# A hybrid decoder layer on eight cores: one PSUM ring, state summands kept in PSUM, merged ScalarE copies, and a rearranged ConvFFN

## The chip, the cores and the metric

The kernel runs on all 8 cores of one Trainium2 chip, the same program on each. A core has TensorE (PE, matmuls), VectorE (DVE), ScalarE (ACT), GpSimd (POOL) and SyncE (SP, which here only issues transfers); PEld is TensorE's loading of the stationary operand. Matmuls write PSUM, which has 8 banks of 512 fp32 columns on each of 128 partitions; VectorE and ScalarE read it, GpSimd does not. The time is the device time of the slowest core in microseconds (us). The traced execution is that of core 3, the slowest of the profiled execution.

## The reference

```python
def rwkv7_step(S, inp):
    r, w, k, v, a, b = inp
    sa = jnp.einsum('bhij,bhj->bhi', S, a)
    S = S * w[:, :, None, :] + sa[..., None] * b[:, :, None, :] + v[..., None] * k[:, :, None, :]
    y = jnp.einsum('bhij,bhj->bhi', S, r)
    return S, y

def conv_ffn(u, w_up, conv_w, conv_b, w_down):
    hid = u @ w_up
    hid = (hid * conv_w[0] + shift_right(hid, 1) * conv_w[1]
           + shift_right(hid, 2) * conv_w[2] + conv_b)
    gate, val = jnp.split(hid, 2, axis=-1)
    return (jax.nn.silu(gate) * val) @ w_down

# one layer; h is (2, 16 + 8192, 1024): 16 meta tokens ahead of the sequence
u = rms_norm(h, norm1_w); p = u @ w_in
y_rwkv = rwkv7_mixer(p[..., :RWKV_IN], ...)     # 8 heads of 64, scan over all tokens, group norm, gate
y_attn = swa_mixer(p[..., RWKV_IN:], ...)       # 8 query heads, 2 key heads, window 128, meta keys, sinks
h = h + jnp.concatenate([y_rwkv, y_attn], -1) @ w_out
h = h + conv_ffn(rms_norm(h, norm2_w), ...)     # hidden size 2816, twice: gate and value
```

## The kernel before

Each core takes one batch row and 2048 of its tokens, and recomputes the recurrent state over what lies ahead: 65 chunks of 128 tokens. There is no communication between cores. Every engine's program is written out as a list, so the order on an engine is the order of the code; semaphores join the engines. Three passes follow one another, each ended by a meeting of all engines.

**RWKV.** The superblocks `SBS` are 12 of four chunks, one of one chunk (48) and 8 of two chunks. The first 12 only carry the state; the last 9 are "full" and give outputs. `STEPS` gives each pair of chunks 11 steps, and spreads the 20 `prep` pieces of the next superblock over the steps of this one: rows are normalised and turned (pieces 0 to 2), projected (pieces 3 to 11, `proj_of`: two blocks of eight matmuls per piece), and scaled by decays (pieces 10 to 19, VectorE and POOL on 512 columns at a time). In `delta`, step 0 and 1 turn four operands to token order (`tk`, copied by ScalarE one by one, L814), steps 1 and 2 form products of the chunk with itself (`NL`, `AR`, `Rk`), and steps 3 to 8 invert a triangular matrix by levels: `L2` and `N2` are squares, each copied by ScalarE (L819, L824), and `T` is added to the inverse `TT` by VectorE (L968) with all 64 columns of each head at each level. Step 9 applies it (`TA`, `Ul`, L827, L828), step 10 gives the transition matrix `Mc`.

The state of a pair runs one pair later, in `state`, at steps 0 to 3 (two halves of 64 tokens for each chunk): the summands `A` of both halves go to a bank pair, ScalarE copies them to `Ap` (L841), each half multiplies `Mc` with the state (`S`, a bank of its own), and VectorE adds `Ap` (L996). In full superblocks, `ya` (from this chunk) is copied by ScalarE (L845), and `yb` (from the state) is added to it by VectorE (L1000); `norm_out` does the group norm two and three steps on.

PSUM banks are handed out by a `Ring`: `take` gives the next bank in turn, and makes TensorE wait for whoever read that bank last; `take2` gives an aligned pair. RWKV has a ring of all 8 banks (`ringR`).

**Attention** over 18 chunks has `ringP` (2 banks, projections, norms, output), `ringT` (2 banks, transposes), one pair for the scores and one for the values. `scores(ch, 1)` waits for the exponential of `scores(ch, 0)` (L1248). Five steps per chunk: scores 0, scores 1, output projection of the chunk before in two halves, values.

**FFN.** Four quarters `qi` of 512 tokens, 22 column blocks `fc`, each with a gate and a value half: up-projection on TensorE (`up`, 16 matmuls of 512 columns, L1673), first tap with bias on ScalarE (`tap`, L1732), second and third tap on VectorE (`conv`), silu on ScalarE, product `actT` on VectorE (quarter 0) or POOL (L1826). The convolution reaches two tokens back, so VectorE does columns 1 to 511 and 2 to 511 with long instructions and the first one and two columns with short ones (L1781, L1784) from a halo `hal`. A tap waits for the product two blocks before, because `cA2` and `cB2` hold two blocks. The down-projection of a quarter (`down`, 176 matmuls) comes after block 0 of the next quarter. The rows of the next quarter are squared by ScalarE and normalised by VectorE in blocks 2 and 12 (`SQ_AT`) and turned by TensorE after blocks 3, 4, 13 and 14 (`TR_AT`).

Of the kernel before, what the change touches and what calls it, by code (L numbers as in the profile page):

```python
# [7 lines left out]
BF16 = mybir.dt.bfloat16  # L8
# [118 lines left out]
def build_program():  # L127
# [27 lines left out]
    def alloc(stack):  # L155
# [11 lines left out]
    pcq = pall[:, 2:6, :]  # L167
    pbank = [pall[:, i, :] for i in range(6)]
    pbh = [pall[:, i, :].bitcast(BF16) for i in (6, 7)]
# [45 lines left out]
    B_tok, K_tok, V_tok, Ul = (  # L215
        [[sb("%s%d%d" % (nm, p, c), [128, 512], BF16) for c in range(2)] for p in range(2)]
        for nm in ("B_tok", "K_tok", "V_tok", "Ul"))
    Mc = [[sb("Mc%d%d" % (p, c), [128, 2, 256], BF16) for c in range(2)] for p in range(2)]
    Ap = [sb("Ap%d" % c, [128, 2, 256]) for c in range(2)]

    A_tok, TA, W1 = ([sb("%s%d" % (nm, c), [128, 512], BF16) for c in range(2)] for nm in ("A_tok", "TA", "W1"))
# [4 lines left out]
    TT = [[sb("TT%d%d" % (c, i), [128, 2, 256], BF16) for i in range(2)] for c in range(2)]  # L226
# [65 lines left out]
    hal = [sb("hal%d" % i, [128, 88]) for i in range(2)]  # L292
# [15 lines left out]
    cB = [sb("cB%d" % i, [128, 512]) for i in range(2)]  # L308
    print("[mem] FFN pass free bytes/partition:", nc.sbuf_bytes_remaining)
# [52 lines left out]
    p_L2, p_N2, p_T = on("pe_level", 3)  # L362
    l_L, l_N = on("act_level", 2)
    l_T, = on("dve_level", 1)
    p_TA, p_W1, p_Ul, p_M = on("pe_delta", 4)
    e_TA, e_W1, e_Ul = on("act_delta", 3)
    e_M, = on("dve_delta", 1)
    p_A, p_S = on("pe_state", 2)
    e_A, = on("act_state", 1)
    e_S, = on("dve_state", 1)  # L370

    p_G, p_ya, p_yb, p_mu, p_var = on("pe_out", 5)
    e_ya, y_sq, y_ln, y_rs = on("act_out", 4)
    e_G, d_GT, e_y, y_c, y_n, y_a, y_o = on("dve_out", 7)

    ringP = Ring(pbank[0:2])
    ringC = Ring(pbank[2:6], [pcq[:, 0:2, :], pcq[:, 2:4, :]])
    ringT = Ring(pbh)
    ringB = Ring(pbank)
    ringR = Ring([pall[:, i, :] for i in range(8)], [pall[:, i:i + 2, :] for i in (0, 2, 4, 6)])  # L380
    rings = (ringP, ringC, ringT, ringB, ringR)
# [84 lines left out]

    def tok64(c, s):

        return slice(c * 128 + 64 * s, c * 128 + 64 * s + 64)
# [22 lines left out]
    def pass_end(e, q, nm, which):  # L492
        end[nm].done(e.drain(), which)
        for other in ENGS:
            if other != nm:
                q.wait_ge(*end[other][which])

# [7 lines left out]
    def rwkv_pe(e, q):  # L505
# [54 lines left out]
        def blocks(key, left, lcol, right, rcol, psig, freed, fkey):  # L560

            b = ringR.take(q, key, (freed, fkey))
            for h in range(8):
                for s in range(2):
                    ins = e.matmul(b[sub64(s), f64(h) if rcol is f3 else h64(h)], left[(sub64(s),) + lcol(h)], right[(sub64(s),) + rcol(h)],  # L565
# [1474 lines left out]
```

## Time and profile before

| | us |
|---|---|
| median of 3 runs (lowest, highest) | 2673.55 (2673.26, 2676.08) |
| profiled execution, its own time | 2666.74 |
| its span, core 3 (the cores: 2655.4 to 2665.2) | 2665.2 |
| busy: PE, PEld, DVE | 2003.6, 1245.6, 1710.2 |
| busy: ACT, POOL | 1655.5, 689.6 |

The passes lie one after another in the trace, so times are read within a pass. Busy matmuls are pipelined: a busy TensorE is not one at its peak. The clock that TensorE was granted was 0.85 of full speed over the span.

### The profile page before, as it was taken

The numbers are of one execution on the slowest core, as the hardware profiler recorded it, in microseconds if no ns is written. First come the engines' busy times: TensorE is split into PE (matmuls) and PEld (weight loads), VectorE is DVE, ScalarE is ACT, GpSimd is POOL, SyncE is SP. The second block draws the span as 40 slices with busy tenths as digits, with TensorE's granted clock in tenths as the row PEclk, the third lists the DMA queues.
The fourth block names the chain that finished last, engine by engine and source line by source line (L and its number), as shares of the span: only waits on it lengthen the run. The fifth ranks groups of instructions, "written<-read, shape, count | busy, mean of one in ns | idle before, by whom it ended". The sixth has DMA issues, their size and how long they took to land.

```text
span 2665.2 us, 85517 instructions; the slowest of 8 cores (2655.4 to 2665.2 us)
## 1 busy us (share of the span) xinstructions
PE 2003.6 (75%) x35760; PEld 1245.6 (47%) x35760; DVE 1710.2 (64%) x2826; ACT 1655.5 (62%) x3312; POOL 689.6 (26%) x1152
## 2 busy tenths in 40 slices
PE   2677887778777877777777776368784778888897
PEld 1355555555555556655555555234442333333333
DVE  2677667766677667777777777434452673949493
ACT  3787777877788878877777776354441542626141
POOL 0333223331233313322221221023336500212131
PEclk9778888888878988978888787578996899999998
DMA  5010110000110010000000001513328912011101
GB/s 167 33 34 3 35 34 35 19 19 34 35 34 9 29 34 12 19 19 18 18 18 18 18 2 58 133 43 77 84 54 144 162 36 75 20 63 32 56 9 48
DMA packets 56921, 119.53 MB, mean 45 GB/s; under 512 B 6816, under 2 KB 30368, under 8 KB 56544
## 3 DMA queue, kind: packets, MB, share of 16 engines
q1 hardware_dynamic: 26016, 94.15, 10.3%
q0 software_dynamic: 30528, 19.90, 5.8%
q8 instruction: 291, 4.77, 0.7%
q14 instruction: 86, 0.70, 0.1%
HBM read 116.62 MB, written 17.30 MB: 50 GB/s over the span
## 4 chain that ended last, share of the span: by engine, by line
PE 36%; DVE 25%; ACT 21%; issue 12%; DMA 3%; POOL 2%; POOLq 1%; DVEq 0%; SPq 0%; ACTq 0%
PE pall L532 12%; PE pall L1681 6%; PE pall L565 5%; DVE TT L968 2%; ACT xsq L746 2%; PE pall L1226 2%; DVE t L943 2%; PE pall L1295 2%; DVE hd L1778 2%; DVE cB L1778 2%; ACT NL L819 1%; DVE At L941 1%; DVE t L930 1%; POOL wu L1195 1%; ACT NL L824 1%
## 5 line engine op out<-in xcount | busy, mean ns | idle before, releaser
L532 PE MATMUL pall<-uT,w_in_bf 128*128 128x256 bf16 (+2 forms) x1872 | 338.8, 339 | 23.7 <-DVE kbuf L910 21.4
L1673 PE MATMUL pall<-u2T,wu 128*128 128x512 bf16 x1408 | 328.2, 389 | 23.1 <-DVE hal L1776 17.6
L532 PEld LDWEIGHTS pall<-uT,w_in_bf 128*128 128x128 bf16 x1872 | 182.4, 104 | 161.2 <-issue 60.2
L565 PE MATMUL pall<-NL 64*64 64x64 bf16 x9360 | 210.5, 200 | 45.8 <-ACT NL L824 16.3
L565 PEld LDWEIGHTS pall<-NL 64*64 64x64 bf16 x9360 | 186.9, 116 | 112.6 <-issue 110.7
L968 DVE TENSOR_TENSOR TT<-pall,TT 128x512 bf16<-128x512 f32 x325 | 208.4, 681 | 47.3 <-PE pall L565 46.4
L766 ACT ACTIVATE tmp<-pall,pc 128x256 f32<-128x256 f32 (+2 forms) x234 | 132.0, 571 | 153.5 <-PE pall L532 152.2
L1673 PEld LDWEIGHTS pall<-u2T,wu 128*128 128x128 bf16 x1408 | 134.5, 99 | 192.1 <-issue 48.4
L1063 POOL COPY carry<-tmp 128x1 f32<-128x1 f32 x234 | 43.5, 186 | 686.4 <-ACT tmp L766 685.8
L565 PE MATMUL pall<-TT,NL 64*64 64x64 bf16 x5200 | 146.9, 208 | 86.0 <-DVE TT L968 70.5
L819 ACT ACTIVATE NL<-pall 128x512 bf16<-128x512 f32 x325 | 193.0, 605 | 20.1 <-PE pall L565 20.0
L1732 ACT ACTIVATE hd<-pall,cb,cw 128x512 f32<-128x512 f32 x88 | 66.2, 776 | 207.6 <-PE pall L1673 140.9
L1681 PE MATMUL pall<-w_dn_bf,actT 128*128 128x512 bf16 x704 | 159.4, 391 | 34.5 <-DVE cB L1781 14.6
L565 PEld LDWEIGHTS pall<-TT,NL 64*64 64x64 bf16 x5200 | 126.1, 123 | 120.2 <-issue 116.2
L824 ACT ACTIVATE NL<-pall 128x512 bf16<-128x512 f32 x260 | 159.8, 615 | 1.9 <-PE pall L565 1.8
L1094 POOL TENSOR_TENSOR TT<-NL,eye 128x512 bf16<-128x512 bf16 x65 | 74.9, 1153 | 303.5 <-DVE NL L957 303.5
L1087 POOL TENSOR_TENSOR Kt<-kf,ep 128x512 bf16<-128x512 f32 (+2 forms) x84 | 95.1, 1132 | 162.5 <-ACT gC L804 161.9
L543 PE MATMUL pall<-rn,bones 128*128 128x512 f32 (+2 forms) x168 | 109.4, 743 | 29.2 <-ACT rn L787 27.8
L1732 ACT ACTIVATE cA<-pall,cb,cw 128x512 f32<-128x512 f32 x88 | 66.2, 777 | 102.0 <-POOL actT L1826 52.3
L1681 PEld LDWEIGHTS pall<-w_dn_bf,actT 128*128 128x128 bf16 x704 | 70.2, 100 | 123.7 <-issue 45.5
L1826 POOL TENSOR_TENSOR actT<-cB,cA 128x512 bf16<-128x512 f32 x33 | 41.8, 1268 | 329.5 <-ACT cB L1740 262.6
L910 DVE SCALAR_TENSOR_TENSOR kbuf<-pall,pc,tmp 128x256 f32<-128x256 f32 (+2 forms) x120 | 69.1, 581 | 90.1 <-ACT tmp L766 88.7
(238 smaller groups left out, 5012.2 us busy)
## 6 DMA issues: line engine op xcount, KB each, us to landing
xb<-xl SPq DMA_DIRECT2D x65, 512.0 KB, 4.1
hb<-hmid SPq DMA_DIRECT2D x33, 512.0 KB, 3.5
wu<-w_up POOLq DMA_DIRECT2D x176, 64.0 KB, 3.6
xbc<-xl SPq DMA_DIRECT2D x18, 512.0 KB, 7.5
hmid<-xrc SPq DMA_DIRECT2D x17, 512.0 KB, 3.5
out<-hb SPq DMA_DIRECT2D x16, 512.0 KB, 2.7
w_dn_bf<-w_down POOLq DMA_DIRECT2D x22, 256.0 KB, 20.4
kbuf<-w_in SPq DMA_DIRECT2D x4, 896.0 KB, 5.8
```

The costliest lines, as they stand in the source:

```text
L532: ins = e.matmul(b[:, 0:W], w_in[:, dk, cc * 128:(cc + 1) * 128], uT[:, dk, 0:W], start=(dk == 0), stop=(dk == 7))
L543: p_ks.done(e.matmul(b[:, 0:W], bones[:, :], rn[hp % 2][:, 0:W], start=True, stop=True), (t, hp))
L565: ins = e.matmul(b[sub64(s), f64(h) if rcol is f3 else h64(h)], left[(sub64(s),) + lcol(h)], right[(sub64(s),) + rcol(h)], start=True, sto ...
L766: ins = e.activation(out=tmp[z % 2][:, 1:W + 1], in_=ringR["pj", t, cc][:, 0:W], func=AF.Copy, scale=pc[:, MU + cc:MU + cc + 1])
L819: ins = e.activation(out=L_[x][n], in_=two(ringR["L2", ch, lev]), func=AF.Copy)
L824: ins = e.activation(out=N_[x][n], in_=two(ringR["N2", ch, lev]), func=AF.Copy)
L968: ins = e.tensor_tensor(out=TT[x][n][:, :, :], in0=two(ringR["T", ch, lev]), in1=TT[x][o][:, :, :], op=ALU.add)
L1087: d_Kt.done(e.tensor_tensor(out=Kt[p][:, hp, 0:W], in0=kf[hp % 2][:, 0:W], in1=ep[hp % 2][:, 0:W], op=ALU.mult)._wait_ge(*k_kf[t, hp]), (t ...
L1673: ins = e.matmul(bm[:, :], wu[fc][:, dk, wo:wo + 128], u[:, dk, 2:514], start=(dk == 0), stop=(dk == 7))
L1681: ins = e.matmul(b[:, :], actT[:, fc, c4 * 128:(c4 + 1) * 128], w_dn[:, fc, half * 512:(half + 1) * 512], start=(fc == 0), stop=(fc == NFC ...
L1732: ins = e.activation(out=cA2[s][:, :], in_=m[:, :], func=AF.Identity, bias=cb[:, col:col + 1], scale=cw[:, 3 * col:3 * col + 1])
L1778: f_c1.done(e.scalar_tensor_tensor(out=b[:, 1:512], in0=m[:, 0:511], scalar=w1, in1=a[:, 1:512], op0=ALU.mult, op1=ALU.add), (qi, fc, gv))
```

## The change

It does the following.

- One ring of 8 banks in all three passes; `scores`, `values` and the FFN take from it.
- `A` stays in PSUM: each half of the state is accumulated onto it, and VectorE copies the sum. Likewise `yb` is accumulated onto `ya`. `Ap` and its copy go.
- ScalarE copies two 512-column tiles by one instruction: the `tk` copies, `L` and `N` of a level, `TA` and `Ul`. The tiles lie in joint buffers for it (`AB`, `KV`, `TU`).
- The `T` products and sums of level `lev` take only columns 2^(lev+1) to 63 of each head, in place; the last square takes 32 columns (`L32`).
- The order of the steps: the summands of a pair's first chunk and the second half-states move ahead of `delta`, or after the first `prep` piece in full superblocks.
- FFN: columns 0 and 1 of each quarter ("edges") of all 44 half-blocks are gathered by ScalarE (`edge`) and computed once per quarter; `conv` works on columns 2 to 511, both first sums ahead of both second ones. The halo products of quarter 0 of a block share a bank and are copied by ScalarE. Squares, norms and transposes are moved apart, two blocks of the next quarter precede a down-projection, it waits for the last gates one by one, and its first token tile, with the edges, comes last.

```diff
-    ringP = Ring(pbank[0:2])
-    ringC = Ring(pbank[2:6], [pcq[:, 0:2, :], pcq[:, 2:4, :]])
-    ringT = Ring(pbh)
-    ringB = Ring(pbank)
     ringR = Ring([pall[:, i, :] for i in range(8)], [pall[:, i:i + 2, :] for i in (0, 2, 4, 6)])
...
+    def span(lev):
+        return 2 ** (lev + 1), 64
+    def second_early(prev, k):
+        return prev is not None and is_full(prev[0]) and k % 2 == 0 and k < 2 * len(prev[3])
...
-                    blocks(("L2", ch, lev), N_[x][o], f3, L_[x][o], f3, p_L2, l_L, (ch, lev))
                     if lev < 4:
-                        blocks(("N2", ch, lev), L_[x][o], f3, N_[x][o], f3, p_N2, l_N, (ch, lev))
+                        b = ringR.take2(q, ("LN", ch, lev), (l_L, (ch, lev)))
+                        fill(b[:, 1, :], N_[x][o], f3, L_[x][o], f3)
+                        p_L2.done(fill(b[:, 0, :], L_[x][o], f3, N_[x][o], f3), (ch, lev))
+                    else:
+                        blocks(("L2", ch, lev), N_[x][o], f3, L_[x][o], f3, p_L2, l_L, (ch, lev), 0, 32)
...
+        def summands(pr, k):
...
+                b = ringR.take2(q, ("A", ch), (e_S, 2 * ch + 1))
+                for h in range(8):
+                    hp, hf = h // 2, h % 2
+                    for z in range(2):
+                        o = b[sub64(hf), z, h64(hp)]
+                        e.matmul(o, B_tok[par][x][sub64(z), h64(h)], Ul[par][x][sub64(z), h64(h)], start=(hp == 0), stop=False)
+                        ins = e.matmul(o, K_tok[par][x][sub64(z), h64(h)], V_tok[par][x][sub64(z), h64(h)], start=False, stop=False)
+                p_A.done(ins, ch)
+        def half(pr, k):
...
+            q.wait_ge(*e_M[ch])
+            if u > 0:
+                q.wait_ge(*e_S[u - 1])
+            q.wait_ge(*p_A[ch])
+            b = ringR["A", ch]
+            for h in range(8):
+                hp, hf = h // 2, h % 2
+                ins = e.matmul(b[sub64(hf), s, h64(hp)], Mc[par][x][sub64(hf), s, h64(hp)], Sst[u % 3][sub64(hf), h64(hp)], start=False, stop=(hp == 3))
+            p_S.done(ins, u)
...
         for prev, pr, k, pieces in STEPS:
+            if prev is not None and k == 0:
+                summands(prev, k)
+            if prev is not None and k % 2 == 1:
+                state(prev, k)
             if pr is not None:
                 delta(pr, k)
-            if prev is not None:
+            if prev is not None and k % 2 == 0:
+                if k > 0:
+                    summands(prev, k)
                 state(prev, k)
             for args in norm_steps(prev, k):
                 norm_out(*args)
-            for t, i in pieces:
+            if second_early(prev, k) and not pieces:
+                half(prev, k + 1)
+            for n, (t, i) in enumerate(pieces):
...
                 prep(t, i)
+                if second_early(prev, k) and n == 0:
+                    half(prev, k + 1)
...
-                    ins = e.tensor_tensor(out=TT[x][n][:, :, :], in0=two(ringR["T", ch, lev]), in1=TT[x][o][:, :, :], op=ALU.add)
+                    cols = span(lev)
+                    ins = e.tensor_tensor(out=cut(TT[x], *cols), in0=cut(two(ringR["T", ch, lev]), *cols), in1=cut(TT[x], *cols), op=ALU.add)
...
+            e_S.done(e.tensor_copy(out=Sst[(u + 1) % 3][:, :], in_=ringR["A", u // 2][:, k % 2, 0:256])._wait_ge(*p_S[u]), u)
...
         def scores(ch, g):
-            if g == 1:
-                q.wait_ge(*sc_e[ch, 0])
-            elif ch > HALO_CH:
-                q.wait_ge(*sc_e[ch - 1, 1])
+            b = ringR.take2(q, ("sc", ch, g), (sc_e, (ch, g)))
...
-    SQ_AT = {2: (0, 1), 12: (2, 3)}
-    TR_AT = {3: 0, 4: 1, 13: 2, 14: 3}
+    SQ_AT = {3: (0, 1), 12: (2, 3)}
+    NO_AT = {fc + 1: cs for fc, cs in SQ_AT.items()}
+    TR_AT = {6: 0, 7: 1, 15: 2, 16: 3}
+    D_ORDER = (1, 2, 3, 0)
+    F_AHEAD = 2
...
         def down(qi, c4):
             ci = 1 + 4 * qi + c4
+            if c4 == D_ORDER[-1]:
+                q.wait_ge(*f_ea[qi])
...
+                    if c4 == D_ORDER[0] and half == 0 and fc >= NFC - 3:
+                        q.wait_ge(*f_ac(qi, fc))
...
-                q.wait_ge(*f_ac(qi, NFC - 1))
+                q.wait_ge(*f_ac(qi, NFC - 4))
...
+                at = edge[:, col, 4 * qi + 2:4 * qi + 2 + 2 * n].rearrange("p (a t) -> p a t", t=2)
+                f_c0.done(e.activation(out=at, in_=both_ends(m, n), func=AF.Copy), (qi, fc, gv))
...
         def conv(qi, fc):
...
+            for gv in range(2):
+                a, b, m, w = parts(gv)
+                ins = e.scalar_tensor_tensor(out=b[:, 2:512], in0=m[:, 1:511], scalar=cw[:, w + 1:w + 2], in1=a[:, 2:512], op0=ALU.mult, op1=ALU.add)
+                f_c1.done(ins._wait_ge(*f_c0[qi, fc, gv]), (qi, fc, gv))
+            for gv in range(2):
+                a, b, m, w = parts(gv)
+                ins = e.scalar_tensor_tensor(out=a[:, 2:512], in0=m[:, 0:510], scalar=cw[:, w + 2:w + 3], in1=b[:, 2:512], op0=ALU.mult, op1=ALU.add)
+                f_cv.done(ins._wait_ge(*f_c1[qi, fc, gv]), (qi, fc, gv))
...
             if kind == "fc":
+                if fc == NFC - 1:
+                    edge_sums(qi)
                 conv(qi, fc)
+                if fc == NFC - 1:
+                    edge_gate(qi)
```

## Rows read from the trace of the kernel before

**Rows 1.** Busy time by stage: stretch, length, PE PEld DVE ACT POOL, PEclk, DMA.

```profile
98.00:1095.00 997.00, 779.45 (x21356) 553.99 (x21356) 690.29 (x931) 801.78 (x1565) 279.33 (x431) 0.84 0.08 28
1095.00:1696.00 601.00, 439.48 (x10101) 322.61 (x10100) 432.02 (x825) 416.32 (x900) 129.65 (x345) 0.81 0.06 19
1696.00:2062.00 366.00, 250.45 (x1584) 127.56 (x1584) 146.71 (x202) 155.66 (x290) 133.31 (x200) 0.81 0.44 96
2062.00:2665.00 603.00, 502.54 (x2600) 228.37 (x2600) 400.12 (x818) 236.62 (x487) 120.61 (x136) 0.93 0.22 56
```

**Rows 2.** Busy time, as rows 1: a superblock's halves; a full superblock.

```profile
438.90:485.60 46.70, 37.79 (x945) 24.57 (x944) 21.40 (x32) 34.44 (x63) 4.84 (x19) 0.95 0.13 47
485.60:524.90 39.30, 26.55 (x845) 20.06 (x843) 36.97 (x44) 33.38 (x68) 19.13 (x16) 0.79 0.01 3
1340.90:1412.90 72.00, 54.27 (x1215) 39.51 (x1205) 52.70 (x101) 51.42 (x112) 16.03 (x45) 0.81 0.06 18
```

**Rows 3.** Timeline of PE, two RWKV steps: start, length, instruction.

```profile
545.68 3.63 PE L532 MATMUL pall<-uT,w_in_bf 128*128 128x512 bf16 x16
...
550.88 3.63 PE L532 MATMUL pall<-uT,w_in_bf 128*128 128x512 bf16 x16
```

**Rows 4.** Waits, RWKV without outputs: us in total, times, longest.

```profile
DVE S L996 <- ACT Ap L841: 57.4, 46, 3.0
...
PE pall L661 <- ACT V_tok L814: 26.7, 11, 2.9
```

**Rows 5.** Waits, RWKV with outputs.

```profile
DVE rn L1000 <- ACT rn L845: 31.2, 17, 3.6
```

**Rows 6.** Waits, attention.

```profile
PE pall L1255 <- ACT ef L1370: 24.1, 14, 5.4
...
PE pall L1295 <- DVE qf L1428: 3.6, 7, 0.7
```

**Rows 7.** Timeline of PE, FFN: nine up-projection blocks; first and last down-projection.

```profile
2268.01 31.41 PE L1673 MATMUL pall<-u2T,wu 128*128 128x512 bf16 x144
...
2208.13 40.02 PE L1681 MATMUL pall<-w_dn_bf,actT 128*128 128x512 bf16 x176 [7.76 <-DVE actT L1790]
...
2621.12 40.03 PE L1681 MATMUL pall<-w_dn_bf,actT 128*128 128x512 bf16 x176 [12.12 <-POOL actT L1826]
```

**Rows 8.** Instruction groups by form, FFN on DVE: busy us, mean ns.

```profile
L1783 DVE SCALAR_TENSOR_TENSOR cA<-pall,cw,cB 128x510 f32<-128x510 f32 x88 | 65.8, 748 | 9.5 <-DVE cB L1781 0.5
...
L1781 DVE SCALAR_TENSOR_TENSOR cB<-hal,cw,cA 128x1 f32<-128x1 f32 x88 | 39.1, 444 | 0.0
```

**Rows 9.** Waits, FFN.

```profile
PE pall L1657 <- DVE u2tok L1765: 28.1, 6, 8.1
```

**Rows 10.** Instruction groups by form, RWKV on DVE and ACT.

```profile
L968 DVE TENSOR_TENSOR TT<-pall,TT 128x512 bf16<-128x512 f32 x325 | 208.4, 681 | 47.3 <-PE pall L565 46.4
...
L996 DVE TENSOR_TENSOR S<-pall,Ap 128x256 bf16<-128x256 f32 x130 | 54.6, 420 | 82.1 <-ACT Ap L841 57.5 <-PE pall L678 24.5
...
L914 DVE CAST Vt<-albuf 128x256 bf16<-128x256 f32 x32 | 9.4, 294 | 1.1
...
L819 ACT ACTIVATE NL<-pall 128x512 bf16<-128x512 f32 x325 | 193.0, 605 | 20.1 <-PE pall L565 20.0
...
L741 ACT ACTIVATE uT<-pall 128x1024 bf16<-128x1024 bf16 x33 | 34.1, 1034 | 10.5 <-PE pall L515 9.6
```

**Rows 11.** Timeline of ACT and POOL, quarter 3 of the FFN.

```profile
2600.11 1.45 ACT L1732 ACTIVATE cA<-pall,cb,cw 128x512 f32<-128x512 f32 x2 [2.21 <-POOL actT L1826]
...
2601.45 0.62 ACT L1740 ACTIVATE hd<-hd 128x512 f32<-128x512 f32 x1
...
2602.92 1.27 POOL L1826 TENSOR_TENSOR actT<-hd 128x512 bf16<-128x512 f32 x1 [2.90 <-DVE hd L1784]
```

**Rows 12.** Timeline of ACT, quarter 0: first taps of two blocks.

```profile
2197.39 0.78 ACT L1732 ACTIVATE hd<-pall,cb,cw 128x512 f32<-128x512 f32 x1 [3.23 <-DVE hal L1776]
...
2202.72 0.78 ACT L1732 ACTIVATE cA<-pall,cb,cw 128x512 f32<-128x512 f32 x1 [3.24 <-DVE actT L1790]
```

## What was predicted

> **What bounds the kernel now.** I read the busy time by stage first [rows 1]. The kernel is four programs in a row: RWKV over twelve superblocks of four chunks (98 to 1095 us), RWKV with outputs (to 1696), attention (to 2062) and FFN (to 2665). In no stage is an engine full: TensorE is busy for 78%, 73%, 68% and 83% of them. So each stage has to be opened.
>
> One superblock of four chunks is 86.0 us, the sum of the first two rows of [rows 2], and it has two faces. In the half with the projections (46.7 us) TensorE is busy for 37.8 us; its last seven steps come 5.20 us apart, projection block to projection block [rows 3], and I found no idle gap there, so in those 36 us only less TensorE work would help. The first four steps, some 10 us, are a chain through ScalarE's copies. In the other half (39.3 us) VectorE is busy for 37.0: it is the bound. In the superblocks with outputs (72.0 us) no engine passes 54.3 us: the chain jumps between all three.
>
> Then the waits. In the first RWKV stage VectorE waits 57.4 us for `Ap`, the ScalarE copy of the state's summands, and TensorE 26.7 us to get the bank for them, which `V_tok`'s copy still holds [rows 4]. With outputs, VectorE waits 31.2 us, 17 times, for the ScalarE copy of `ya` [rows 5]. In attention TensorE waits 24.1 us at the second group's scores for the exponential of the first, which sits in the one score buffer, and some us for the two-bank ring [rows 6].
>
> In the FFN a block of up-projections is 3.49 us of TensorE (31.41 / 9) and a quarter's down-projections are 40.0 us [rows 7], so a quarter needs 22 x 3.49 + 40.0 = 116.8 us. From the start of the first to that of the last down-projection it takes (2621.12 - 2208.13) / 3 = 137.7. The difference is VectorE, whose convolution spends a 444 ns instruction on one column, twice per block [rows 8], and TensorE waiting 28.1 us for normalised rows [rows 9] and 12.1 us for the last gate [rows 7].
>
> **The change, part by part.** The sum is made against the profiled execution, 2666.7 us (span 2665.2); the median of the runs shown is 2673.6, 6.8 above, and I add that back at the end.
>
> *Copies merged by twos.* Per chunk ScalarE loses two `tk` copies, four level copies, one of `TA` and `Ul`, and `Ap`; with outputs also `ya`. A 512-column copy is 0.605 us and a 1024-column one 1.034 [rows 10], so a merged pair costs 0.18 us less by means; the copies overlap in a row, so I take a third of that, 0.06 x 7 = 0.4 us a chunk. `Ap` and `ya` are a whole copy each. The price is latency: the merged copy starts only after both products, one product (about 0.4 us) later than the first copy did. That is covered as long as ScalarE is the one behind; the consumer sits a step later.
>
> The Trainium skill (ScalarE: Activation LUTs, "What ACT_TABLE_LOAD costs") says that back-to-back ACTIVATEs overlap by about 93 ns of their 186 ns of fixed time, so each one merged away is worth 0.09 us. By it the seven would be 0.65 us a chunk; the row's difference between the two widths, 0.43 us for 512 columns, agrees with its 0.833 ns per column.
>
> *Triangular levels.* TensorE issues as many matmuls as before, so I give it nothing. VectorE's sums shrink from 512 columns to 496, 480, 448, 384 and 256, together 496 columns less per chunk; by (681 - 420) ns for 256 columns [rows 10] that is 0.51 us a chunk. In the VectorE-bound half with two chunks this is 1.0 us off the path.
>
> *The state.* The sum 128x256 from PSUM with `Ap` (420 ns) becomes a plain copy. No row has an fp32 copy out of PSUM. Below: the cast of the same size from SBUF, 294 ns [rows 10], would give 0.13 us; above: no gain. I take no gain, since the nearest row reads PSUM as well.
>
> The Trainium skill (VectorE: DVE Perf Modes, "Why PSUM operands drop a tier") speaks against a gain here: an fp32 operand in PSUM leaves VectorE at one element per cycle, so dropping the second operand buys nothing. By it this term is 0, by the cast's row it would be 0.13 us x 130 = 17 us of VectorE.
>
> *What it costs.* The bank pair of `A` is now held from the products until the second half-state has been copied, some 8 banks of the ring later. The reordering (second half ahead of the next step, or after its first piece) makes that just fit; the next products and transposes in TensorE's queue stand behind the take of that pair and wait for VectorE's copy. From below 0; from above the longest wait for `Ap` now, 3.0 us [rows 4], per chunk.
>
> Sum for RWKV. First stage, per superblock: VectorE-bound half 1.0 from the levels and 0.3 of its waits; first four steps of the other half 1.0 from `Ap` and the earlier bank; TensorE-bound steps 0. That is 2.3 us in 86.0, and 997 / 86.0 = 11.6 of them: **27 us**. With outputs, per 72.0 us: 1.0 from the levels, 0.5 of ScalarE's chain, 1.8 of the 3.7 us (2 x 31.2 / 17) that VectorE waits for `ya`: 3.3 x 8.4 = **28 us**. Where the stall goes: the group norm behind `ya` starts earlier, and its Ln/Exp are then late next.
>
> *Attention.* With eight banks the second scores no longer wait for the first exponential, and no projection waits for a pair of banks: 24.1 + 3.6 us [rows 6]. TensorE's queue runs on into the output projection of the chunk before and then meets the wait for the weighted scores, so I keep two thirds: **18 us**.
>
> *FFN.* VectorE loses four small instructions per block and the halo copies; what replaces them is six sums over 88 columns, one silu and one product per quarter, beside the last block, and they are needed only by the token tile that the new order takes last. Two loops remain. (a) Quarters 1 to 3: taps 1.45, silu 0.62, POOL's gate 1.27 [rows 11], with hand-offs of some 0.15 together 3.49 us, for the next taps wait for the gate two blocks back. That is TensorE's own 3.49. So TensorE bounds, barely; the new end copies on ScalarE could add up to 0.2 a block (13 us in all). From the first to the last down-projection: 3 x 40.0 + 64 blocks x 3.49 (two blocks now go ahead, so 64, not 65) + 8 transposes x 0.45 (an estimate) + 11 us left of waits = 358, against 413.0: 55 us. (b) Quarter 0, gate on VectorE: taps come 5.33 us apart [rows 12]; the two one-column steps lie in that loop, 0.9 us by their mean, so 4.4, still above TensorE's. 22 x 0.9 = 20, less 3.5 for the block that now goes ahead: 17. Together **72 us**.
>
> Sum: 27 + 28 + 18 + 72 = 145, so 2666.7 - 145 = 2521.7; on the scale of the median 2528.
>
> **The rivals.** *1. The held pair eats RWKV's gain.* For: TensorE takes banks in order, and now waits for VectorE, the fuller engine, where it waited for ScalarE. Against: VectorE no longer waits for `Ap`. FFN and half of attention stay: 2673.6 - 81 = 2592.
>
> *2. The waits come back in full.* The three RWKV waits add to 57.4 + 26.7 + 31.2 = 115 us in place of 55: 2673.6 - 115 - 18 - 72 = 2468. Against: in the VectorE-bound half a wait removed turns only into the next one.
>
> *3. The FFN stays in its loop.* If end copies and hand-offs hold the block period at 3.95 instead of 3.49, 64 x 0.46 = 29 us are lost: 2557.
>
> *4. Slower.* The place: TensorE's take of the bank pair behind `A`, once for each of 65 chunks. The price per chunk from which it decides: 145 / 65 = 2.2 us over what is counted. At the bound of 3.0 us for each and with no RWKV gain, 2673.6 - 90 + 195 = 2779. Against: the copy it waits for is 0.42 us and nothing new stands ahead of it on VectorE.
>
> **How the numbers follow.** The likeliest, 2528 (its own range 2490 to 2570), has 0.55; rival 1 0.17, rival 2 0.13, rival 3 0.10, rival 4 0.05. The range 2455 to 2605 reaches to rivals 1 to 3 and leaves out rival 4 and the tails of 1 and 2, about 0.15. 0.2% of the median, 5.3 us, is about what a measurement of this kernel can tell from no change. All cases but the fourth are far beyond it: faster 0.94, same 0.02, slower 0.04.
>
> **What would show it.** FFN: starts of down-projections about 119 us apart in place of 137.7, blocks of 3.5 us with TensorE never idle; if they are 3.9 or more, rival 3. RWKV: steps with projections still 5.2 us apart, the VectorE-bound half near 38 us, no wait of VectorE for ScalarE at the state. A wait of TensorE for the state's copy of a us or more per chunk, at the transposes or products, is rival 1 or 4. Attention: no wait of TensorE for the exponential at the scores, a longer one ahead of the values. Wrong altogether is the forecast if the FFN's end is not at least 50 us nearer to its start.

## The result and the profile after

The changed kernel takes 2588 us (2587.8 and 2588.7; the ratio to the kernel before is 0.9677, 95% interval 0.9653 to 0.9701). So it is 86 us faster, where 145 were forecast: inside the range of 2455 to 2605, but at the number of rival 1 (2592) and not near 2528. That it lies inside is luck in part: the range was made wide enough to reach to the rivals, and the forecast for RWKV missed in its sign. Two further executions, disturbed on one die, are left out.

Where the 59 us are missing is told best by stages. A mark is the GpSimd copy `gC` that ends a superblock's preparation (L1082 before, L1138 after). The table gives, as means over the eight cores of one profiled execution: eleven superblocks between the marks of the first and the last four-chunk superblock, the one-chunk superblock, the eight full ones, attention from the last mark to the FFN's first up-projection, and the FFN to the end of its last down-projection. Kernels e1 to e12 are the experiments below.

| us | first 11 | one chunk | full 8 | attention | FFN |
|---|---|---|---|---|---|
| before | 932.2 | 58.7 | 540.3 | 444.2 | 583.3 |
| after | 921.8 | 63.1 | 557.9 | 423.7 | 509.6 |
| e1 outputs behind delta | 922.1 | 62.9 | 550.6 | 424.3 | 509.0 |
| e2 summands behind delta | 921.7 | 62.8 | 548.1 | 426.1 | 509.5 |
| e3 both | 922.3 | 62.8 | 547.8 | 424.0 | 515.5 |
| e4 RWKV of before | 933.2 | 58.7 | 540.7 | 426.1 | 513.6 |
| e5 copies unmerged | 929.6 | 63.8 | 555.3 | 426.6 | 509.5 |
| e6 wide sums | 920.2 | 63.1 | 556.5 | 425.5 | 510.0 |
| e7 `Ap` copied | 939.2 | 61.7 | 548.7 | 426.1 | 510.0 |
| e8 e1 and `ya` copied | 924.3 | 63.3 | 550.6 | 428.5 | 509.0 |
| e9 full: `Ap`, old order | 924.6 | 63.3 | 544.5 | 422.7 | 509.4 |
| e10 all: `Ap`, old order | 939.8 | 61.3 | 540.9 | 425.1 | 510.6 |
| e11 FFN's old stages | 923.4 | 63.2 | 555.4 | 426.7 | 526.8 |
| e12 one score at a time | 923.5 | 63.1 | 556.7 | 437.6 | 509.5 |

e11 and e12 leave RWKV as in the changed kernel, so the three rows tell how well an RWKV stage repeats: within 2.5 us. Differences below 4 us mean nothing there. Attention is the same program from "after" to e11, and those twelve rows lie from 422.7 to 428.5, 6 us apart. In e3 and e4 two cores each took 528 to 535 us in the FFN, which raises those two means.

FFN (-73.7) and attention (-20.5) came as forecast (-72, -18). RWKV did not: -10.4, +4.4 and +17.6 make +11.6 where -55 stood. The busy times between the same marks, first of the kernel before (core 3), then of the changed one (core 7): stretch, length, PE PEld DVE ACT POOL, granted clock, DMA.

```profile
97.60:1029.40 931.80, 727.41 (x19464) 508.63 (x19464) 645.12 (x833) 744.79 (x1423) 264.17 (x386) 0.84 0.08 28
1029.40:1087.80 58.40, 46.90 (x1743) 40.97 (x1743) 40.00 (x86) 51.74 (x129) 15.40 (x47) 0.94 0.05 13
1087.80:1627.80 540.00, 403.21 (x8994) 298.34 (x8988) 393.59 (x759) 393.80 (x862) 127.06 (x344) 0.82 0.07 23
```

```profile
97.60:1022.20 924.60, 724.81 (x19464) 504.43 (x19464) 620.11 (x834) 698.73 (x1078) 265.57 (x386) 0.82 0.08 28
1022.20:1085.60 63.40, 49.26 (x1752) 43.73 (x1754) 39.26 (x88) 47.87 (x96) 15.31 (x46) 0.84 0.04 12
1085.60:1646.10 560.50, 411.56 (x8980) 306.53 (x8978) 384.52 (x757) 369.31 (x727) 127.64 (x345) 0.79 0.07 22
```

VectorE and ScalarE lost work as meant: ScalarE 46 us in the first stretch and 24 in the full one. The stages hardly shortened with them. The waits tell where the time went. First the superblocks without outputs in the changed kernel, which answer to [rows 4]: TensorE, then VectorE; us in total, times, longest.

```profile
PE pall L699 <- DVE S L1048: 34.2, 32, 2.1
PE pall L666 <- ACT TU L887: 32.8, 15, 3.5
...
PE pall L581 <- DVE S L1048: 20.2, 12, 3.1
...
PE pall L603 <- DVE S L1048: 8.1, 11, 0.7
```

```profile
DVE S L1048 <- PE pall L699: 22.1, 15, 1.9
```

VectorE's 57.4 us for `Ap` and TensorE's 26.7 for `V_tok` are gone. In their place TensorE waits for the state's copy (`S`, L1048): 62.5 us in these three rows (9.8 us in the kernel before), where it is TensorE's next half-state, its squares and its transposes that stand behind it.

Then the full superblocks, which answer to [rows 5]: VectorE's waits.

```profile
DVE ep L1059 <- ACT kf L901: 54.8, 13, 6.2
...
DVE rn L1043 <- PE pall L744: 10.0, 7, 1.8
```

The 31.2 us for `ya`'s copy (26.7 of them in the eight superblocks shown here) have become 10.0 for TensorE's second product. But the group norm behind it (`ep` waits for ScalarE's Ln and Exp in `kf`) now makes VectorE wait for 54.8 us; before, this wait was

```profile
DVE ep L1011 <- ACT kf L855: 32.4, 13, 6.3
```

Attention, which answers to [rows 6]: TensorE's waits. The score products (L1311) no longer wait for the exponential, and no wait for it anywhere is above 4.6 us in all; the output projection (L1350) waits more for `ycat` and the values (L1331) for POOL's product, as the prediction had it.

```profile
PE pall L1350 <- DVE ycat L1504: 17.5, 7, 6.4
PE pall L1331 <- POOL pTm L1579: 16.2, 7, 12.8
```

The FFN, which answers to [rows 7]: TensorE's timeline, start and length, with five and eight blocks of up-projection and the first, second and last down-projection.

```profile
2179.76 4.69 PE L1761 MATMUL pall<-w_dn_bf,actT 128*128 128x512 bf16 x21
2187.79 35.30 PE L1761 MATMUL pall<-w_dn_bf,actT 128*128 128x512 bf16 x155 [3.34 <-DVE actT L1894]
2222.93 17.52 PE L1749 MATMUL pall<-u2T,wu 128*128 128x512 bf16 x80
...
2246.02 27.93 PE L1749 MATMUL pall<-u2T,wu 128*128 128x512 bf16 x128
...
2307.70 38.15 PE L1761 MATMUL pall<-w_dn_bf,actT 128*128 128x512 bf16 x176
...
2537.87 4.69 PE L1761 MATMUL pall<-w_dn_bf,actT 128*128 128x512 bf16 x21
2547.30 35.20 PE L1761 MATMUL pall<-w_dn_bf,actT 128*128 128x512 bf16 x155 [4.74 <-POOL actT L1934]
```

A block is 17.52 / 5 = 3.50 us with no gap inside a run of blocks, and from the first to the last down-projection it is (2537.87 - 2179.76) / 3 = 119.4 us a quarter: the forecast was 3.49 and 119. In quarter 0 two halves of 1.94 us make a block of 3.88.

### The profile page after: what moved, and what is told of

It reads as the page before. It is cut to its first block, busy times and chain, and to the rows that moved or that the text cites. A ratio compares the mean times of both kernels' runs of the same rounds, so it can differ in the third digit from the quotient of the medians.

```text
span 2587.2 us, 84104 instructions; the slowest of 8 cores (2569.9 to 2587.2 us)
## 1 busy us (share of the span) xinstructions
PE 1989.8 (77%) x35760; PEld 1253.5 (48%) x35760; DVE 1580.7 (61%) x2460; ACT 1577.2 (61%) x2845; POOL 695.6 (27%) x1152
## 4 chain that ended last, share of the span: by engine, by line
PE 44%; DVE 20%; ACT 19%; issue 9%; POOL 3%; DMA 3%; POOLq 1%; SPq 0%; ACTq 0%; DVEq 0%
PE pall L545 12%; PE pall L581 7%; PE pall L1761 6%; PE pall L1749 4%; PE pall L603 2%; PE pall L1285 2%; ACT NL L881 2%; DVE t L987 2%; DVE TT L1012 1%; PE pall L556 1%; POOL wu L1254 1%; PE pall L1350 1%; POOL actT L1934 1%; DVE At L985 1%; ACT xsq L805 1%
## 5 line engine op out<-in xcount | busy, mean ns | idle before, releaser
L545 PE MATMUL pall<-uT,w_in_bf 128*128 128x256 bf16 (+2 forms) x1872 | 360.9, 353 | 6.5 <-DVE S L1048 5.2
L881 ACT ACTIVATE NL<-pall 128x1024 bf16<-128x1024 f32 x260 | 251.4, 1018 | 24.4 <-PE pall L581 23.3
L581 PE MATMUL pall<-NL 64*64 64x64 bf16 (+1 forms) x9360 | 209.1, 201 | 60.8 <-DVE S L1048 19.1
L1012 DVE TENSOR_TENSOR TT<-pall,TT 128x496 bf16<-128x496 f32 (+4 forms) x325 | 177.5, 580 | 67.2 <-PE pall L581 65.4
L1749 PEld LDWEIGHTS pall<-u2T,wu 128*128 128x128 bf16 x1408 | 134.8, 98 | 165.2 <-issue 11.9
L1815 ACT ACTIVATE cA<-pall,cb,cw 128x510 f32<-128x510 f32 x88 | 66.3, 776 | 146.7 <-PE pall L1749 115.0
L581 PE MATMUL pall<-TT,NL 64*64 64x60 bf16 (+3 forms) x4160 | 107.4, 201 | 51.3 <-DVE kbuf L954 23.9
L873 ACT ACTIVATE AB<-pall 128x1024 bf16<-128x1024 bf16 x65 | 66.3, 1020 | 109.6 <-PE pall L603 109.6
L581 PEld LDWEIGHTS pall<-TT,NL 64*64 64x64 bf16 x4160 | 94.3, 120 | 54.5 <-issue 54.1
L1934 POOL TENSOR_TENSOR actT<-cB,cA 128x510 bf16<-128x510 f32 x33 | 41.9, 1268 | 266.0 <-PE pall L1761 190.4
L1135 POOL TENSOR_TENSOR kf<-kbuf,kf 128x512 f32<-128x512 f32 (+2 forms) x84 | 105.9, 1261 | 7.0
```

What stands on the lines that cost most here:

```text
L545: ins = e.matmul(b[:, 0:W], w_in[:, dk, cc * 128:(cc + 1) * 128], uT[:, dk, 0:W], start=(dk == 0), stop=(dk == 7))
L581: ins = e.matmul(b[sub64(s), to], left[(sub64(s),) + lcol(h)], right[(sub64(s),) + at], start=True, stop=True)
L881: ins = e.activation(out=NL[x][n][:, :, :, :].rearrange("p f z c -> p z f c"), in_=ringR["LN", ch, lev].rearrange("p z (f c) -> p z f c", ...
L1012: ins = e.tensor_tensor(out=cut(TT[x], *cols), in0=cut(two(ringR["T", ch, lev]), *cols), in1=cut(TT[x], *cols), op=ALU.add)
L1135: k_kf.done(e.tensor_tensor(out=f, in0=kbuf[:, hp, 0:W], in1=f, op=ALU.mult)._wait_ge(*k_a1[t, hp]), (t, hp))
L1749: ins = e.matmul(bm[:, :], wu[fc][:, dk, wo:wo + 128], u[:, dk, 2:514], start=(dk == 0), stop=(dk == 7))
```

## The experiments

The first question was whether the RWKV stages pay for the new order of the steps, for the held bank pair, or for the merged copies.

**e1, outputs behind delta**: the odd state step of full superblocks stands behind `delta` again, on TensorE and on VectorE.

```diff
-            if prev is not None and k % 2 == 1:
+            if prev is not None and k % 2 == 1 and not is_full(prev[0]):
                 state(prev, k)
...
-            if prev is not None and k % 2 == 0:
+            if prev is not None and (k % 2 == 0 or is_full(prev[0])):
```

> In full superblocks only, the state step of odd steps (products y, the accumulation onto them, VectorE's copy to yt) goes behind delta again, as in the kernel before; the half-states stay early. Theory A (order): in the changed kernel the squares of level 0 begin 27 to 30 us after a superblock's transition products instead of 24.5, since y waits for the half-state's copy and stands ahead of the next transposes and of the squares; then full superblocks fall from 74.2 to about 71 us, the stage from 560 to about 538, and the time from 2588 to about 2565. Theory B (merged copies or the held pair lengthen the chain itself): the squares stay at 27 us or later, and the time stays within 5 us of 2588.

Ratio 0.9660 (0.9624 to 0.9696); the full stage fell by 7.3 us to 550.6, a third of what theory A said. It had the place right: the first squares come 25 us after the transition products again (27 in the changed kernel, medians). But TensorE did not wait less for it: its idle time in the stage (length less busy time, means of eight cores) is 148.1 us in the changed kernel and 150.3 in e1, while its busy time is 409.9 and 400.3. Theory A missed what is late next. This is the superblock from 1345 us on in e1 (core 4), TensorE's squares (`NL`) and first level sums:

```profile
1370.44 1.20 PE L581 MATMUL pall<-NL 64*64 64x64 bf16 x64
...
1375.71 0.69 PE L581 MATMUL pall<-NL 64*64 64x64 bf16 x32
1379.94 0.98 PE L581 MATMUL pall<-NL 64*64 64x64 bf16 x32 [3.55 <-ACT lwbuf L816]
...
1381.11 1.09 PE L581 MATMUL pall<-TT,NL 64*64 64x62 bf16 x32
```

The second level's squares now take a pair of banks at once, and one of them is still held by ScalarE's sigmoid into `lwbuf`. TensorE waits 22.7 us for that in seven superblocks, as the first row shows (e1), where the kernel before waited 13.7 (second row).

```profile
PE pall L581 <- ACT lwbuf L816: 22.7, 7, 3.6
...
PE pall L565 <- ACT lwbuf L757: 13.7, 7, 2.0
```

**e2, summands behind delta**, and **e3, both**: `summands(prev, 0)` moves to the even branch of the loop.

```diff
-            if prev is not None and k == 0:
-                summands(prev, k)
...
-                if k > 0:
-                    summands(prev, k)
+                summands(prev, k)
```

> The summands A of a pair's first chunk are taken behind delta of step 0, so the four transposes come ahead of them, in all superblocks. Theory A (order): each of 33 pairs gains the 0.7 us by which the transposes started later, about 20 us, seen as transposes 0.4 to 0.7 us after the transition products where it is 1.1, and first stage superblocks of 83 instead of 84 us. Theory B (held pair): the pair is now taken later and copied later, the next takes wait longer for the half-state's copy, and the time stays within 5 us or rises.

> Both reorderings together. Theory A: the two gains add, 2588 - 23 - 20 = about 2545. Theory B: within 8 us of 2588.

e2: 0.9636 (0.9600 to 0.9671); e3: 0.9656 (0.9623 to 0.9689). The first eleven superblocks did not move in either (921.7, 922.3): theory A falls there. The full stage lost 9.8 and 10.1 us, so the two reorderings do not add, and e3's time is theory B's. In e2 the pair is still held until the second half-state is copied; only the take of a pair's first chunk stands later, behind the transposes.

**e4, RWKV of before**: the RWKV functions and buffers of the kernel before, with the changed attention and FFN.

> The RWKV pass of the kernel before, with the attention and the FFN of the changed one. If stages add, this has 1530 us of RWKV where the changed kernel has 1548, so about 2570 us: attention 23 and FFN 74 us shorter than before, 2673 - 97 = 2576 by the other way of adding. If RWKV's later end in the changed kernel had been paid back in attention (transfers, weights), it stays at 2588.

0.9652 (0.9602 to 0.9703), its fastest run 2573.3. The RWKV stages are those of the kernel before (933.2, 58.7, 540.7) and attention kept its gain (426.1), so nothing is paid back later. All RWKV edits together cost 10 us by the stages (1532.6 against 1542.8 us); by total times the intervals of e4 and of the changed kernel overlap.

**e5, copies unmerged**: `L` and `N`, `TA` and `Ul`, and the four transposes copied one by one, each on its own product's signal. One of the three places:

```diff
-                        ins = e.activation(out=NL[x][n][:, :, :, :].rearrange("p f z c -> p z f c"), in_=ringR["LN", ch, lev].rearrange("p z (f c) -> p z f c", f=2),
-                                           func=AF.Copy)
+                        ins = e.activation(out=L_[x][n], in_=two(ringR["LN", ch, lev][:, 1, :]), func=AF.Copy)
+                        l_L.done(ins._wait_ge(*p_L2[ch, lev, "L"]), (ch, lev, "L"))
...
+                        ins = e.activation(out=N_[x][n], in_=two(ringR["LN", ch, lev][:, 0, :]), func=AF.Copy)
```

> The changed kernel with ScalarE's copies one by one again, each started by its own product (four for the transposes, L and N of a level, TA and Ul); all else as changed. Theory A (fixed cost, the prediction's): ScalarE gets 7 instructions a chunk more, 0.06 us each, and is not full: between 0 and 15 us slower. Theory B (latency): the merged copy waits for the second product, and the levels' chain is the longer for it; then each level's first copy starts some 0.4 us earlier and the RWKV stages get 10 to 25 us shorter, the full one most.

0.9696 (0.9653 to 0.9739). With the merged copies the first stage is 7.8 us shorter; in the full one -2.6, which is nothing. The time is within theory A's 0 to 15 us, and theory B falls.

**e6, wide sums**: `span` returns all 64 columns at every level.

```diff
-        return 2 ** (lev + 1), 64
+        return 0, 64
```

> The changed kernel with products and sums T over all 64 columns of each head at all levels; all else as changed. Theory A (the prediction's): 0.51 us a chunk come back on VectorE, about 12 us in the first stage and 8 in the full one, 20 us slower. Theory B (absorbed): the levels end earlier only to wait for the last prep pieces (transposes start 4.5 us after the transition products instead of 3.2 to 3.8), so the wide sums cost under 6 us in all.

0.9680 (0.9617 to 0.9742); stages 920.2 and 556.5. The narrow sums bought nothing (theory B), though each is as short as forecast: VectorE's groups by form in the changed kernel, RWKV without outputs, busy us and mean ns, against 681 ns for each in [rows 10].

```profile
L1048 DVE CAST S<-pall 128x256 bf16<-128x256 f32 x92 | 37.9, 412 | 22.2 <-PE pall L699 22.1
...
L1012 DVE TENSOR_TENSOR TT<-pall,TT 128x496 bf16<-128x496 f32 x48 | 30.3, 670 | 20.8 <-PE pall L581 20.8
...
L1012 DVE TENSOR_TENSOR TT<-pall,TT 128x256 bf16<-128x256 f32 x47 | 20.0, 425 | 10.0 <-PE pall L581 9.2
```

**e7, `Ap` copied** in the new order, with a bank of its own for each half-state.

```diff
-            q.wait_ge(*p_A[ch])
-            b = ringR["A", ch]
+            b = ringR.take(q, ("S", u), (e_S, u))
...
-            e_S.done(e.tensor_copy(out=Sst[(u + 1) % 3][:, :], in_=ringR["A", u // 2][:, k % 2, 0:256])._wait_ge(*p_S[u]), u)
+            q.wait_ge(*e_A[u // 2])
+            e_S.done(e.tensor_tensor(out=Sst[(u + 1) % 3][:, :], in0=ringR["S", u][:, 0:256], in1=Ap[k // 2][:, k % 2, :], op=ALU.add)._wait_ge(*p_S[u]), u)
```

> The changed kernel with the summands copied to Ap by ScalarE again, a bank of its own for each half-state and VectorE's sum of two operands; the order of the steps, y in PSUM and merged copies as changed. Theory A (held pair): TensorE's waits for the state's copy, 68.7 us in the first stage, are the price of the pair kept until the second half; they fall under 20 us, VectorE's waits for Ap come back only in part, and the RWKV pass gets 10 to 25 us shorter. Theory B (the change's aim holds): VectorE waits 50 us and more for Ap again, and the pass gets 10 to 25 us longer. Between them: one wait for the other, within 8 us.

0.9707 (0.9664 to 0.9749). The RWKV stages together take 6.8 us more, between the two theories, but they answer oppositely: the first eleven superblocks take 17.4 us more, the full ones 9.2 less. In the first stage both theories read the waits wrongly. VectorE waits only 11.9 us for `Ap` here, since the new order makes the summands early enough; and TensorE waits for the state's copy almost as long as with the held pair (in all 49 us, where the changed kernel has 62; means of eight cores). These are rows of core 4:

```profile
PE pall L700 <- DVE S L1063: 36.5, 30, 2.8
...
PE pall L700 <- ACT rn L852: 14.7, 11, 1.6
...
DVE S L1063 <- ACT Ap L916: 11.9, 11, 1.3
```

So most of those waits are the recurrence itself, one half-state after the other, and not the price of the pair. The second row is a wait that the pair spares: without it each half-state takes a bank in turn, and ScalarE still holds it. It is not where the 17.4 us come from. On the six cores of each run whose traces hold all 19464 matmuls of the stage, TensorE's idle time is 191.4 us in e7 and 199.9 in the changed kernel. What is longer in e7 is its busy time for the same matmuls, 749.4 against 722.3 us, at a granted clock of 0.78 against 0.83 (means). Why the clock is lower in e7 was not found.

**e8, `ya` copied** again, on e1's order.

> As e1 (outputs behind delta), and ya is copied by ScalarE and yb added by VectorE as in the kernel before. Theory A (the wait moved): in the changed kernel VectorE waits no more for ya but 22 us longer for the group norm's Ln and Exp and ScalarE 12 us longer for the centred y, so the accumulation bought nothing: the full stage stays within 4 us of e1's 551. Theory B (accumulation is worth what was forecast, 1.8 us a superblock): 14 us longer than e1. Theory C (it costs): 5 us and more shorter.

0.9667 (0.9627 to 0.9707), full stage 550.6 as in e1: theory A. Accumulating `yb` onto `ya` bought nothing.

**e9 and e10**: `Ap` copied and the state's steps in the order of before, in full superblocks alone (e9) or in all (e10).

> In full superblocks alone, the summands are copied to Ap again, each half-state has a bank of its own, and the state's steps stand behind delta in the order of the kernel before; y in PSUM, merged copies and narrow sums stay, and the superblocks without outputs are as changed. Theory A (held pair and its order cost the full stage, 10 and 7 us by the earlier runs): the full stage falls from 558 to 538 to 544 us, the time to about 2570. Theory B (merged copies and narrow sums cost it): the full stage stays above 550.

> The same in all superblocks: of the RWKV changes only merged copies, narrow sums and y in PSUM remain. Theory A (the order itself costs the first stage; with Ap copied in the new order it took 938.5 us where the kernel before took 931.8): without the new order the first twelve superblocks take about 925 us, by the 7 us that the merged copies were worth, so that A in PSUM with its order brings only 3 more. Theory B (order costs nothing): they stay at 935 or more.

e9: 0.9634 (0.9595 to 0.9674), full stage 544.5, theory A but for half a microsecond. e10, whose full superblocks are the same program: 0.9689 (0.9649 to 0.9730), full 540.9, and the first stage at 939.8: theory B, the order costs the first stage nothing (939.2 with it, in e7). What remains in e10 of the RWKV edits is 7.6 us slower there than the kernel before. In its waits stand 31.5 us of the transition products for the copy of `TA` and `Ul`, which was 24.0 us of the same stretch when `TA` was copied alone (last row, of the kernel before).

```profile
PE pall L671 <- ACT TU L896: 31.5, 15, 3.5
PE pall L689 <- ACT KV L882: 22.3, 10, 2.8
...
PE pall L642 <- ACT TA L827: 24.0, 20, 2.8
```

That is the latency of the merged copy, but it does not make the 7.6 us: the changed kernel has the wait as well (31.2 us in both, means of eight cores), and TensorE's idle time in the stage is 199.1 us before and 198.2 in e10. Its busy time is 731.9 and 740.1, at a granted clock of 0.83 and 0.81 (cores with complete traces).

**e11, the FFN's old stages**: edges batched as changed, the rest of the schedule as before.

```diff
-    SQ_AT = {3: (0, 1), 12: (2, 3)}
-    NO_AT = {fc + 1: cs for fc, cs in SQ_AT.items()}
-    TR_AT = {6: 0, 7: 1, 15: 2, 16: 3}
+    SQ_AT = {2: (0, 1), 12: (2, 3)}
+    NO_AT = {fc: cs for fc, cs in SQ_AT.items()}
+    TR_AT = {3: 0, 4: 1, 13: 2, 14: 3}
...
-    F_AHEAD = 2
+    F_AHEAD = 1
```

> The changed kernel, but squares, norms and transposes of the FFN's rows in the blocks of the kernel before (squares and norms in 2 and 12, transposes after 3, 4, 13, 14) and one block instead of two ahead of a down-projection; edges batched as changed. Theory A (the prediction's): batched edges make the block 3.5 us, the rest saves waits only; blocks stay at 3.5 us and the FFN takes 10 to 20 us longer than 510. Theory B (the stages were the point): the FFN goes above 545.

0.9757 (0.9717 to 0.9797), FFN 526.8: 17 us longer, theory A. What is left, the batched edges and the order of the token tiles, is thus 56 of the FFN's 74 us. Its blocks keep their length, and the waits for normalised rows are longer again, 25.3 us behind the first up-projection in place of 12.8 (28.1 before; means of eight cores):

```profile
2242.58 0.61 PE L1731 MATMUL pall<-ident,u2tok 128*128 128x128 bf16 x8 [3.53 <-DVE u2tok L1853]
...
2246.94 31.40 PE L1749 MATMUL pall<-u2T,wu 128*128 128x512 bf16 x144
2282.25 1.01 PE L1731 MATMUL pall<-ident,u2tok 128*128 128x128 bf16 x8 [3.90 <-DVE u2tok L1853]
```

**e12, one score at a time** in the wide ring.

```diff
+            if g == 1:
+                q.wait_ge(*sc_e[ch, 0])
+            elif ch > HALO_CH:
+                q.wait_ge(*sc_e[ch - 1, 1])
             b = ringR.take2(q, ("sc", ch, g), (sc_e, (ch, g)))
```

> The changed kernel, but each score product waits again for the exponential of the one before it, as when there was one score buffer; the ring of 8 banks stays. Theory A (the prediction's): the score buffer was the greater part of attention's gain, so attention takes 14 to 20 us longer than 424. Theory B (the wider ring for projections is the gain, or the stall moves to the values): under 6 us longer.

0.9765 (0.9715 to 0.9814); attention 437.6, 13.9 us longer, just below theory A's 14. But two cores raise that mean: cores 0 and 1 took 455.1 and 450.8 us at a granted clock of 0.72 and 0.74, the others 428.8 to 437.6 at 0.78 to 0.80, near the changed kernel's 0.79 to 0.81. These six took 432.5 us in the mean: 8.8 longer than the changed kernel, and 7.0 longer than the mean of the twelve rows of the same attention (425.5). That lies between the theories. The old wait is back (core 5):

```profile
PE pall L1315 <- ACT ef L1429: 19.7, 13, 4.1
```

So the score buffer is some two fifths of attention's 20.5 us. Of the rest the wider ring is a candidate; no run separates it.

## Why the prediction was right in the FFN and in attention, and wrong in RWKV

**FFN, -72, measured -73.7: right in its sum.** Between first and last down-projection 358.1 us where 358 stood; that TensorE bounds the block at 3.49 us is seen in the gapless runs. Two terms were mis-sized and cancel. Quarter 0 fell by 23.6 us (from up-projection to down-projection 130.2 before, 106.6 after), not 17; its block fell to 3.88 us, not 4.4. The last down-projection grew from 40.0 to 44.6, with 4.74 us in it for the last gates, which the sum did not have.

**Attention, -18, measured -20.5: right in its sum**, and the stall moved to where it was said to go. Its greater term was mis-sized: two thirds of the 24.1 us for the score buffer are 16, and e12 finds 7 to 9.

**State copy from PSUM valued at nothing: right.** It takes 412 ns where the sum took 420. The Trainium skill (VectorE: DVE Perf Modes, "Why PSUM operands drop a tier"), by which an fp32 operand in PSUM leaves VectorE at one element per cycle, agrees with that row.

**First RWKV stage, -27: the step that failed is the 2.3 us per superblock.** The table gives 10.4 / 11 = 0.9. The term of 1.0 us for the levels measured nothing (e6): the sums are shorter and what follows them waits. The 1.0 for `Ap` and the earlier bank and the 0.3 of VectorE's other waits assumed that a wait taken away shortens the stage. TensorE's idle time stayed: 199.1 us before, 199.9 after (cores with complete traces); the waits for `TT` and for `V_tok` became waits for the state's copy. What fell is its busy time, from 731.9 to 722.3 us at the same clock of 0.83, and the sum had given TensorE nothing.

The chain before, e10, e7, after takes the edits one at a time (e10 adds merged copies and narrow sums, e7 the order, the changed kernel `A` in PSUM): +7.6, -0.6, -17.4. These are what each edit did to the stage, but no wait explains them: they go largely with TensorE's busy time (731.9, 740.1, 749.4, 722.3 us), at clocks of 0.83, 0.81, 0.78 and 0.83. So it is open whether `A` in PSUM by itself, or the clock that came with it, gave the 17.4, and why merged copies cost with `Ap` copied and gain 7.8 us without (e5, where the clock is 0.81 again). The one-chunk superblock, of which the sum had nothing of its own, gave another 4.4 back. That the steps with projections would give nothing was right: two of them start at 455.85 and 461.14 us in the changed kernel, 5.3 us apart.

**Full RWKV stage, -28, measured +17.6: the step that failed is that the held pair and its order cost nothing.** The same chain gives +0.6, +7.8, +9.2: merged copies, narrow sums and `y` together nothing, the new order 8 us (4 if counted from e9), `A` in PSUM 9 us. The two costs are of different kinds, as the last section shows: `A` in PSUM adds waiting, the order TensorE's busy time at a lower clock. And they do not stand alone: with the pair held but its first take behind the transposes (e2) the stage is 548.1. This is rival 1's mechanism, in this stage alone. Of the 1.8 us per superblock that the sum took from VectorE's wait for `ya` nothing came: the wait moved two instructions on, to the Ln and Exp, as the prediction said it would be late next, without charging for it (e8).

**Rivals.** Rival 1's time, 2592, is nearly the measured one, but its mechanism holds for one stage of the two: it had the pair eat the gain in both, and the first stage is shorter with the pair than without (e7). The sign that was to show it, a microsecond and more of TensorE's waiting per chunk (62.5 us over 48 chunks), came in the first stage too and is no sign of the pair, as e7 has most of it without a held pair. Rivals 2 to 4 did not occur.

**A better order.** e2 and e9 have the lowest ratios (0.9636 and 0.9634); e9's stages end 11 us earlier than those of the changed kernel (2561.9 against 2573.3 us, means of eight cores). Their intervals overlap with the changed kernel's, so by total time this is not settled.

## What to carry to other kernels

Price a removed wait by what the engine meets next, and charge for that: here the waits taken out of the RWKV stages, in which no engine is full, came back one or two instructions on, while the same kind of edit paid in full where one engine (TensorE in the FFN) could run without gaps afterwards. An accumulator held in a ring of banks is no edit by itself but a change of the order of everything that takes banks; cost it per stage, since here one stage got shorter with it and another longer. Before a difference between two kernels is put down to a wait, compare the idle and the busy time of the engine: in the first stage the waits changed places and their sum did not move. Merging two copies also merges two takes and two signals: look for who needed only the first.

## What was not expected

The same matmuls took longer in the changed full stage. TensorE's granted clock, a mean over stretches at 1.2 and at 2.4 GHz, was 0.79 of full speed there and 0.82 in e10: 411.6 us busy against 395.4 for the same 8980 matmuls. This is e10's row (core 3), which answers to the last row of the changed kernel's busy times:

```profile
1104.60:1645.20 540.60, 395.41 (x8982) 295.77 (x8980) 385.69 (x757) 378.71 (x742) 127.50 (x345) 0.82 0.07 23
```

In means of eight cores 12.9 of the 17.0 us between e10 and the changed kernel are TensorE's own busy time (397.0 and 409.9). The kernel before had 403.2 us at 0.82 (core 3): TensorE does its work in e10 in 8 us less, most likely by the narrower products, which the forecast had valued at nothing, and the stage was no shorter for it.

e7, which has the new order and `Ap` copied, tells the order and the pair apart. Its cores differ in clock. Three of them (1, 3 and 5) had 0.80 and took 542.1 to 543.2 us, as e10 and e9 do; the others had 0.78 to 0.79 and took 546.8 to 555.7. The shortest core of the changed kernel, with the same busy time, took 11.6 us more than core 3 of e7. First core 3 of e7, then core 4 of the changed kernel:

```profile
1098.50:1640.50 542.00, 402.51 (x8982) 302.28 (x8980) 385.01 (x757) 378.21 (x742) 127.62 (x344) 0.80 0.07 23
1079.60:1633.20 553.60, 401.77 (x8980) 302.29 (x8974) 384.17 (x757) 368.54 (x727) 128.30 (x344) 0.81 0.07 22
```

In means of eight cores TensorE's idle time is 144.0 us in e10, 140.6 in e7 and 148.1 in the changed kernel. So the new order costs TensorE no waiting, only busy time where the clock is lower; keeping `A` in PSUM on top of it costs waiting at an equal clock. Nor does the stage need a low clock to be long: e6, at 0.82 and 403.3 us busy, as the kernel before, still took 556.5 us in it. Why the clock is lower in some cores and kernels is not known; that the order lowers it is not shown.
